# Two residual tiles instead of one, and the next tile's first norm during the feed-forward

**Profile.** How to read it: one execution, slowest core, us unless ns; L and a number is a source line. 1 busy time by engine, 2 the same in 40 slices (tenths; PEclk the granted TensorE clock), 3 DMA queues, 4 the chain that set the end, 5 groups by cost and what they waited for, 6 DMA issues and landing times.

```text
span 3718.9 us, 37677 instructions; the slowest of 8 cores (3692.3 to 3718.9 us)
## 1 busy us (share of the span) xinstructions
PE 2364.6 (64%) x11330; PEld 1135.1 (31%) x11330; DVE 1261.5 (34%) x2849; ACT 1062.1 (29%) x1881; POOL 377.9 (10%) x510
## 2 busy tenths in 40 slices
PE   0017389555885578573795558955785738955587
PEld 0003134222332234231342223422342413422233
DVE  0015621255213632146212552136322462125421
ACT  0014321253213422144312522134221433124321
POOL 2001210102001020011101020010200121010200
PEclk9998599777897789886897868977897868977789
DMA  9999334321343113410333203421234103432133
GB/s 151 111 106 149 58 120 153 102 75 36 126 145 109 40 71 130 167 63 25 125 131 124 75 18 140 149 109 40 94 110 164 64 23 125 144 112 75 52 120 113
DMA packets 93735, 376.11 MB, mean 101 GB/s; under 512 B 6670, under 2 KB 44258, under 8 KB 61794
## 3 DMA queue, kind: packets, MB, share of 16 engines
q1 hardware_dynamic: 56066, 337.38, 26.1%
q0 software_dynamic: 37472, 36.33, 9.6%
HBM read 393.23 MB, written 53.10 MB: 120 GB/s over the span
## 4 chain that ended last, share of the span: by engine, by line
PE 46%; DVE 21%; issue 15%; ACT 8%; DMA 4%; POOL 3%; DVEq 1%; ACTq 0%; POOLq 0%; SPq 0%
PE pf L343 44%; DVE cacc L478 7%; ACT xn L354 3%; POOL ptmp L415 2%; DMA xt<-x 2%; DVE xn L361 2%; DVE cacc L475 1%; DMA wslot<-sc_gb 1%; DMA out<-xt 1%; DVE htmp L606 1%; DVE hsm L589 1%; DVEq L88 1%; DVE xt L361 1%; PE pt L372 1%; ACT csil L487 1%
## 5 line engine op out<-in xcount | busy, mean ns | idle before, releaser
L343 PE MATMUL pf<-hT,wslot 128*128 128x512 bf16 x5120 | 1184.7, 389 | 38.0 <-ACT cbuf L469 12.5
L343 PEld LDWEIGHTS pf<-hT,wslot 128*128 128x128 bf16 x5120 | 508.7, 100 | 675.0 <-issue 108.9
L372 PE MATMUL pt<-ident_b,xn 128*128 128x128 bf16 x768 | 95.0, 305 | 436.4 <-DVE xn L361 360.0
L478 DVE SCALAR_TENSOR_TENSOR cacc<-cbuf,pcol,cacc 128x512 f32<-128x512 f32 x384 | 288.5, 751 | 40.9 <-DVE cacc L478 0.9
L354 ACT ACTIVATE xn<-xt 128x1024 bf16<-128x1024 f32 x96 | 101.4, 1056 | 631.7 <-DVE ssq L352 472.7
L343 PE MATMUL pf<-wslot,hT 128*128 128x512 bf16 (+1 forms) x1280 | 253.5, 340 | 27.4 <-ACT hT L375 11.7
L682 ACT ACTIVATE fsg<-pf 128x512 f32<-128x512 f32 x176 | 105.1, 597 | 472.6 <-PE pf L343 472.5
L343 PE MATMUL pf<-vaug,ktok 128*128 128x257 bf16 x240 | 82.6, 372 | 236.4 <-DVE htmp L606 157.1
L372 PEld LDWEIGHTS pt<-ident_b,xn 128*128 128x128 bf16 x768 | 75.3, 138 | 459.6 <-issue 458.5
L594 ACT ACTIVATE hjunk<-pf,hsm 128x256 bf16<-128x256 f32 x128 | 60.4, 472 | 384.4 <-DVE hsm L593 359.2
L573 POOL CAST Cbf<-Cst 128x514 bf16<-128x514 f32 x120 | 73.9, 615 | 865.4 <-DVE Cst L567 654.3
(11 more groups left out here) (115 smaller groups left out, 2886.9 us busy)
## 6 DMA issues: line engine op xcount, KB each, us to landing
wslot<-sc_wg SPq DMA_DIRECT2D x40, 1024.0 KB, 6.9
wslot<-sc_wu SPq DMA_DIRECT2D x40, 1024.0 KB, 5.2
wslot<-sc_qk SPq DMA_DIRECT2D x32, 1024.0 KB, 5.4
wslot<-sc_wd SPq DMA_DIRECT2D x32, 1024.0 KB, 6.2
xt<-x SPq DMA_DIRECT2D x8, 2048.0 KB, 8.5
wslot<-sc_v SPq DMA_DIRECT2D x16, 1024.0 KB, 10.6
wslot<-sc_o SPq DMA_DIRECT2D x16, 1024.0 KB, 4.9
wslot<-sc_wa SPq DMA_DIRECT2D x16, 1024.0 KB, 5.0
```

The lines of the kernel that those rows point to most:

```text
L343: ins = e.matmul(out_ap, lhsT=l, rhs=r, start=(first and i == 0), stop=(last and i == n - 1))
L372: ins = e.transpose(out=bk[:, i, :], in_=xn[:, cc, i * 128:(i + 1) * 128], identity=ident_b[:])
L478: P.op("dve", (lambda cb, ca, ft, jj: lambda e: e.scalar_tensor_tensor(out=ca[:], in0=cb[:, jj:jj + T], scalar=conv_col(jj, ft), in1=ca[:] ...
```

**Timings so far.**

| | before |
|---|---|
| median of 3 runs | 3720.45 us (3719.88 to 3978.17) |
| profiled execution, its time | 3720.52 us |
| profiled execution, span of the slowest core | 3718.9 us |
| spans of the 8 cores | 3692.3 to 3718.9 us |
| TensorE matmul busy | 2364.6 us (64%) |
| VectorE busy | 1261.5 us (34%) |
| ScalarE busy | 1062.1 us (29%) |
| GpSimd busy | 377.9 us (10%) |
| chain that ended last | PE 46%, DVE 21%, issue 15%, ACT 8%, DMA 4%, POOL 3% |

**Computes.**

```python
h = rms_norm(x, norm1_g)
z = h @ w_in
qk_pre, v, o_pre, i_pre, f_pre, pool_in, gate_pre = split(z)
q, k = split(silu(causal_depthwise_conv(qk_pre, conv_qk)))
hm = mlstm_chunkwise(q * 256 ** -0.5, k, v, i_pre + b_i, log_sigmoid(f_pre + b_f))
hm = hm * rsqrt(mean(hm * hm) + EPS)
y_a = (sigmoid(o_pre) * hm * mh_norm_g) @ w_branch_a
y_b = pool_mixer(pool_in, w_pool, pool_scale) @ w_branch_b
g_a, g_b = split(sigmoid(gate_pre + b_gate))
x = x + (g_a * y_a + g_b * y_b) @ w_out
h2 = rms_norm(x, norm2_g)
x = x + (silu(h2 @ w_gate) * (h2 @ w_up)) @ w_down
return rms_norm(x, final_norm_g)
```

**Change tried.** There are two residual buffers, taken in turn. The next tile's x is loaded after the second norm; its first norm is put between the up and the down projection, and its transposes between the two halves of the down projection. The squares of the norms go to a scratch tile of their own. To make room there are 4 weight slots instead of 5, and `csil`, `hjunk`, `sga` and `sgb` have one buffer instead of two.

```diff
-NSLOT = 5
+NSLOT = 4
...
-        xt = sb("xt", [128, NCH, D], F32)
+        xts = [sb(f"xt{i}", [128, NCH, D], F32) for i in range(2)]
+        sqj = sb("sqj", [128, D], BF16)
...
-        csil = [sb(f"csil{i}", [128, T], F32) for i in range(2)]
+        csil = [sb("csil0", [128, T], F32)] * 2
...
-        hjunk = [sb(f"hjunk{i}", [128, DH], BF16) for i in range(2)]
+        hjunk = [sb("hjunk0", [128, DH], BF16)] * 2
...
-        sga = [sb(f"sga{i}", [128, T], F32) for i in range(2)]
-        sgb = [sb(f"sgb{i}", [128, T], F32) for i in range(2)]
+        sga = [sb("sga0", [128, T], F32)] * 2
+        sgb = [sb("sgb0", [128, T], F32)] * 2
...
-        def rmsnorm(gain_d, dst, dkeys):
+        def rmsnorm(gain_d, src, skeys, dst, dkeys):
             load_gain(gain_d)
...
-                P.op("act", (lambda cc: lambda e: e.activation(out=xn[:, cc, 0:D], in_=xt[:, cc, :], func=AF.Square,
+                P.op("act", (lambda cc, src: lambda e: e.activation(out=sqj[:], in_=src[:, cc, :], func=AF.Square,
...
         for j in range(NT):
...
-            P.op("sp", (lambda r0: lambda e: e.dma_start(out=xt[:], in_=x_d[r0:r0 + T, :].rearrange("(c p) d -> p c d", p=128)))(r0),
-                 writes=xk, dsem=d_x)
-            rmsnorm(g1_d, lambda cc: xn[:, cc, 0:D], xnk)
-            to_feat(D, hT, "hT", DT)
+            xt = xts[j % 2]
+            xk = xkeys(j % 2)
+
+            def load_x(jj):
+                p_ = jj % 2
+                P.op("sp", (lambda rr, p_: lambda e: e.dma_start(out=xts[p_][:], in_=x_d[rr:rr + T, :].rearrange("(c p) d -> p c d", p=128)))(jj * T, p_),
+                     writes=xkeys(p_), dsem=d_xs[p_])
+
+            def norm1(jj):
+                rmsnorm(g1_d, xts[jj % 2], xkeys(jj % 2), lambda cc: xn[:, cc, 0:D], xnk)
+
+            if j == 0:
+                load_x(0)
+                norm1(0)
+                to_feat(D, hT, "hT", DT)
...
-            rmsnorm(g2_d, lambda cc: xn[:, cc, 0:D], xnk)
+            rmsnorm(g2_d, xt, xk, lambda cc: xn[:, cc, 0:D], xnk)
             to_feat(D, hT, "hT", DT)
+            if j + 1 < NT:
+                load_x(j + 1)
...
+            if j + 1 < NT:
+                norm1(j + 1)
             for hf in range(NHD):
+                if j + 1 < NT and hf == NHD - 1:
+                    to_feat(D, hT, "hT", DT)
                 banks = [nextF() for _ in range(NCH)]
...
-            rmsnorm(gf_d, lambda cc: xt[:, cc, :], xk)
+            rmsnorm(gf_d, xt, xk, (lambda xt: lambda cc: xt[:, cc, :])(xt), xk)
```

More of the change, by code:

```diff
@@ L271, in nextT @@
             return pT[i], f"pt{i}"
-        d_x = P.dma_sem("d_x"); d_out = P.dma_sem("d_out")
+        d_xs = [P.dma_sem("d_x0"), P.dma_sem("d_x1")]
+        d_outs = [P.dma_sem("d_out0"), P.dma_sem("d_out1")]
         d_slot = [P.dma_sem(f"d_slot{i}") for i in range(NSLOT)]
@@ L345, in mm_group, with xkeys @@
             P.op("pe", fn, reads=reads, writes=writes)
-        xk = [f"xt{cc}" for cc in range(NCH)]
         xnk = [f"xn{cc}" for cc in range(NCH)]
-        def rmsnorm(gain_d, dst, dkeys):
+        def xkeys(p):
+            return [f"xt{p}_{cc}" for cc in range(NCH)]
+        def rmsnorm(gain_d, src, skeys, dst, dkeys):
             load_gain(gain_d)
@@ L353, in rmsnorm @@
             for cc in range(NCH):
-                P.op("act", (lambda cc: lambda e: e.activation(out=xn[:, cc, 0:D], in_=xt[:, cc, :], func=AF.Square,
-                                                               accum_out=ssq[:, cc:cc + 1]))(cc),
-                     reads=[xk[cc], "ssq"], writes=[xnk[cc], "ssq"])
+                P.op("act", (lambda cc, src: lambda e: e.activation(out=sqj[:], in_=src[:, cc, :], func=AF.Square,
+                                                                    accum_out=ssq[:, cc:cc + 1]))(cc, src),
+                     reads=[skeys[cc], "ssq", "sqj"], writes=["sqj", "ssq"])
             P.op("act", lambda e: e.activation(out=rstd[:], in_=ssq[:], func=AF.Sqrt, bias=epsb[:, 0:1], scale=1.0 / D),
@@ L360, in rmsnorm @@
             for cc in range(NCH):
-                P.op("dve", (lambda cc: lambda e: e.scalar_tensor_tensor(out=dst(cc), in0=xt[:, cc, :], scalar=rstd[:, cc:cc + 1],
-                                                                         in1=g_bc[:], op0=ALU.mult, op1=ALU.mult))(cc),
-                     reads=[xk[cc], "rstd", "g_bc", dkeys[cc]], writes=[dkeys[cc]])
+                P.op("dve", (lambda cc, src: lambda e: e.scalar_tensor_tensor(out=dst(cc), in0=src[:, cc, :], scalar=rstd[:, cc:cc + 1],
+                                                                              in1=g_bc[:], op0=ALU.mult, op1=ALU.mult))(cc, src),
+                     reads=[skeys[cc], "rstd", "g_bc", dkeys[cc]], writes=[dkeys[cc]])
         def to_feat(src_w, dstT, dkey, ntile):
@@ L376, in to_feat @@
                      reads=[bkk], writes=[dkey])
+        store_toks = [None, None]
         for j in range(NT):
@@ L467, in qk_ftile @@
                 cb, ca, cs = cbuf[b], cacc[b], csil[b]
-                cbk, cak, csk = f"cbuf{b}", f"cacc{b}", f"csil{b}"
+                cbk, cak, csk = f"cbuf{b}", f"cacc{b}", "csil0"
                 P.op("act", (lambda bk, cb: lambda e: e.copy(out=cb[:, 3:3 + T], in_=bk[:, 0:T]))(bk, cb), reads=[bkk], writes=[cbk])
@@ L586, in head_front @@
                 sm, smk = hsm[b], f"hsm{b}"
-                hj, hjk = hjunk[b], f"hjunk{b}"
+                hj, hjk = hjunk[0], "hjunk0"
                 P.op("dve", (lambda bN, sm: lambda e: e.tensor_copy(out=sm[:, 4:5], in_=bN[:, DH:DH + 1]))(bN, sm), reads=[bNk, smk], writes=[smk])
@@ L646, in build @@
                     mm_group(bGb[:, 0:T], [(Wgb[:, k, cs_], hT[:, k, :]) for k in range(DT)], reads=["hT", wgbk], writes=[bGbk])
-                    b = dt % 2
+                    b = 0
                     P.op("act", (lambda bGa, b, dt: lambda e: e.activation(out=sga[b][:], in_=bGa[:, 0:T], func=AF.Sigmoid,
@@ L665, in build @@
                              reads=[MIXK, wk], writes=[bkk])
-                    P.op("dve", (lambda cc, bk, hf: lambda e: e.tensor_tensor(out=xt[:, cc, hf * CWD:(hf + 1) * CWD], in0=xt[:, cc, hf * CWD:(hf + 1) * CWD],
-                                                                               in1=bk[:, 0:CWD], op=ALU.add))(cc, bk, hf),
+                    P.op("dve", (lambda cc, bk, hf, xt: lambda e: e.tensor_tensor(out=xt[:, cc, hf * CWD:(hf + 1) * CWD], in0=xt[:, cc, hf * CWD:(hf + 1) * CWD],
+                                                                                   in1=bk[:, 0:CWD], op=ALU.add))(cc, bk, hf, xt),
                          reads=[bkk, xk[cc]], writes=[xk[cc]])
-            rmsnorm(g2_d, lambda cc: xn[:, cc, 0:D], xnk)
+            rmsnorm(g2_d, xt, xk, lambda cc: xn[:, cc, 0:D], xnk)
             to_feat(D, hT, "hT", DT)
+            if j + 1 < NT:
+                load_x(j + 1)
             for i, (f0, n) in enumerate(fch):
@@ L700, in build @@
                     bk, bkk = banks[cc]
-                    P.op("dve", (lambda cc, bk, hf: lambda e: e.tensor_tensor(out=xt[:, cc, hf * CWD:(hf + 1) * CWD], in0=xt[:, cc, hf * CWD:(hf + 1) * CWD],
-                                                                               in1=bk[:, 0:CWD], op=ALU.add))(cc, bk, hf),
+                    P.op("dve", (lambda cc, bk, hf, xt: lambda e: e.tensor_tensor(out=xt[:, cc, hf * CWD:(hf + 1) * CWD], in0=xt[:, cc, hf * CWD:(hf + 1) * CWD],
+                                                                                   in1=bk[:, 0:CWD], op=ALU.add))(cc, bk, hf, xt),
                          reads=[bkk, xk[cc]], writes=[xk[cc]])
-            rmsnorm(gf_d, lambda cc: xt[:, cc, :], xk)
-            tok = P.op("sp", (lambda r0: lambda e: e.dma_start(out=out_d[r0:r0 + T, :].rearrange("(c p) d -> p c d", p=128), in_=xt[:]))(r0),
-                       reads=xk, writes=["out_d"], dsem=d_out, store=True)
-        P.final_wait("sp", [tok])
+            rmsnorm(gf_d, xt, xk, (lambda xt: lambda cc: xt[:, cc, :])(xt), xk)
+            tok = P.op("sp", (lambda r0, xt: lambda e: e.dma_start(out=out_d[r0:r0 + T, :].rearrange("(c p) d -> p c d", p=128), in_=xt[:]))(r0, xt),
+                       reads=xk, writes=[f"out_d{j % 2}"], dsem=d_outs[j % 2], store=True)
+            store_toks[j % 2] = tok
+        P.final_wait("sp", [t_ for t_ in store_toks if t_ is not None])
         P.emit()
```

**Predicted.** The prediction took a serial chain between two tiles, not any engine, to bound the kernel there. From 3720 us, less 224 us at the boundaries, plus 24 us for the slots, it forecast 3520 us, range 3475 to 3575.

**After the run.** Change in run time: -5.3%.

| | before | after |
|---|---|---|
| median of all runs | 3723.31 us (10 runs) | 3517.66 us (9 runs) |
| ratio to before, 95% interval | | 0.9465 (0.9438 to 0.9491) |
| span of the slowest core, profiled | 3718.9 us | 3514.7 us |
| TensorE matmul busy | 2364.6 us (64%) | 2370.6 us (67%) |
| VectorE, ScalarE busy | 1261.5, 1062.1 us | 1264.7, 1062.2 us |

A forecast was written before the change was run, and what follows sets the result against it.

The forecast's parts named there:

- 224 us saved: Between tiles: 37 us sooner, less at most 4.7 us for transposes, gives 32 us at each of 7 boundaries.
- 24 us given back: Four weight slots instead of five remove the gate stage's load-ahead; 3 us a tile, most of it hidden.
- The chain, not an engine, bounds the boundary.: Between two tiles a serial chain, not any engine, sets the time; TensorE idles 38.27 us.
- The store and load are only a part.: The change takes store, load, first norm and transposes out of the boundary chain; no separate size for each.
- The first norm hides behind half of the down projection.: Next tile's norm needs about 13 us of ScalarE and VectorE, hidden by 88 down-projection matmuls lasting 19 us.
- The transposes cost at most 4.7 us.: Transposes, now inside the down-projection, count against the gain at each boundary, at most 4.7 us.
- The final norm is not hidden: Gate sums follow the final norm; TensorE stands until about 14 us, then 16 matmuls (3.4 us), last copy about 17 us.
- What follows the last pool copy moves with it.: After the pool inputs: the last copy's 37 us gain was counted at the boundary, without examining later work.
- Four slots cost 3 us a tile in the merge.: Each half refills all four slots at 5.0 us a load, mostly behind 28 matmuls; 24 us in all.
- The strongest fear: Gate stage loads exposed one after another, 4 x 5.0 us in two halves of 8 tiles: 320 us, about 3816 us.
- The single scratch buffers cost nothing.: Shared scratch buffers should cost nothing, as TensorE needs 6 us per use.

**Why the prediction was right.**

The main cause of the 5.35% is the serial chain between two tiles: final norm, store, load of x, first norm and transposes kept TensorE idle for 38.27 us at a boundary. The change takes all but the final norm out of that chain, and one wait of 8.34 us is left in its place. By the starts of TensorE's first instruction of each stage it saves 31.5 us at each of 7 boundaries, 220.7 us, and gives 22.3 us back in the gated merge. The forecast was 224 us saved, 24 us given back and 3520 us; measured were 3517.66 us.

- *The chain, not an engine, bounds the boundary.* Right. TensorE's matmuls took 2364.6 us before and 2370.6 us after, and no other engine had less to do; TensorE's waits for the norms fell from 360.0 to 102.0 us.
- *The store and load are only a part.* The forecast took the whole chain. With the load of x ahead but the first norm and transposes still behind the final norm, TensorE stood still 24.31 us and the kernel took 0.9837 of before; with the norm ahead too, 0.9465. So more than half of the gain comes from moving the norm.
- *The first norm hides behind half of the down projection.* Right: from 1032.39 to 1044.25 us beside matmuls that run until 1050.33.
- *The transposes cost at most 4.7 us.* They cost 3.2 us, the gap between the two halves.
- *The final norm is not hidden; the gate sums wait for it, and TensorE stands still until about 14 us after the last residual sum.* Right in mechanism: it went on after 12.4 us. The 16 matmuls behind took 5.93 us, not 3.4. So the last copy of the pool inputs came after 18.45 us (forecast 17), 35.3 us sooner than before; less 3.2 us for the transposes that is 32.1 us, where 32 was forecast. The mechanism was forecast; that the figures agree so closely is partly luck, as three small errors (in the wait, in these matmuls and in the transposes) nearly cancel.
- *What follows the last pool copy moves with it.* The forecast took this for granted and did not look there. A second chain runs there beside TensorE's own: GpSimd's window sums and VectorE's pooled sums, some 14 us, with a small sum (`ebl`) behind them that frees a matmul bank. It moved along: that sum came 65.0 us after the last residual sum before and 27.4 us after, and TensorE waited for it only 9.5 us in all before and 4.2 us after. But it had little slack: with the change the sum came less than 3 us before the matmuls that need its bank. With the final norm put between the gate sums and the pooled sums the wait of 8.34 us was gone, the waits for this sum rose to 64.8 us and those for an activation behind the norm's squares from 19.4 to 55.7 us, and the kernel took 0.9549 of before, slower than with the change as it stands. With the norm's scalings put behind the pooled sums the waits for this sum fell to 5.9 us, and two runs took 3485 and 3490 us. So on this point the forecast held without having been worked out.
- *Four slots cost 3 us a tile in the merge.* It is 2.8 us (22.3 us over 8 tiles). Four slots alone made the kernel before 0.59% slower and its merge 16.0 us longer; no run shows where the other 6.3 us come from. The strongest fear, that the loads would stand exposed one after another for 320 us, did not come about: TensorE waited 28.1 us for these weights in all, against 13.1 before.
- *The single scratch buffers cost nothing.* Right: alone, with the separate scratch for the squares, they gave 1.0002 of before (0.9977 to 1.0027).

The higher mean clock (0.831 to 0.848) is no second cause: TensorE's matmuls took no less time in all than before. Less idle time by itself gives the rise: in before the stretch from 1104.70 to 1142.80 us, in which TensorE waits, has a granted clock of 0.55, and 204.2 us at 0.55 taken out of 3718.9 us at 0.831 leave 0.847 (an estimate from these figures).

The way of reading is the one that the Trainium skill gives in "Perfetto Trace Analysis", section "Optimization Strategy": find the gaps on the engine in question and determine what blocks it. Here the gap and its releaser led to the right cause. But the releaser of a gap was only the last link of one chain: with the wait for the gate sums taken away, a chain beside it that had been nearly as long held TensorE instead.

**What to carry to other kernels.**

When one buffer holds a tile from load to store, write out the chain between the last matmul of a tile and the first of the next, link by link; double buffering pays for the load, but here most of the gain lay in putting the next tile's norm, too, ahead of the previous tile's last operations in each engine's program order. Before moving an operation off such a chain, look for the second chain that starts behind the same operation, here the pooled sums behind the final norm. One weight slot fewer cost 2 to 3 us a tile here, mostly as short waits for weights, so it was a cheap source of room.

**What the runs showed of the hardware.**

A wait of 8.34 us in the middle of a busy stretch cost more than itself here. Busy by stretch in after (stretch, length, PE, PEld, DVE, ACT and POOL busy, granted clock, DMA share, GB/s):

```profile
1073.40:1077.00 3.60, 3.58 (x21) 1.43 (x17) 0.20 (x2) 3.11 (x5) 0.00 (x0) 1.00 0.00 0
1077.00:1085.30 8.30, 0.00 (x0) 0.01 (x1) 5.95 (x7) 2.74 (x7) 5.44 (x4) 0.67 0.00 1
1085.40:1091.00 5.60, 5.60 (x16) 1.94 (x15) 1.72 (x5) 0.59 (x1) 3.41 (x5) 0.58 0.92 225
```

Before the wait the granted clock is 1.00, 2.4 GHz, and 16 matmuls take 3.61 us. Over the wait it is 0.67, and the 16 equal matmuls behind it run mostly at the lower level of 1.2 GHz (mean 0.58) and take 5.93 us, 2.3 us more. The Trainium skill states in "TensorE: Matmul & The Clock Gate", Part 1, "What's actually happening": "the default state is throttled, and activity releases the throttle." The trace agrees, with 0.58 behind the wait against 1.00 before it.

The same clock made the moved transposes cheaper. Before, behind the long wait, 32 of them took 4.05 us at a granted clock of 0.50 (first two rows, the wait and the transposes); after, between two stretches of matmuls, 1.91 us at 1.00 (third row):

```profile
1104.70:1142.80 38.10, 0.00 (x0) 0.00 (x0) 7.32 (x11) 11.07 (x19) 0.00 (x0) 0.55 0.45 158
1142.80:1147.60 4.80, 4.05 (x32) 3.10 (x32) 3.50 (x3) 3.04 (x3) 0.00 (x0) 0.50 0.00 0
```

```profile
1050.30:1053.50 3.20, 1.91 (x32) 1.62 (x30) 0.69 (x1) 2.45 (x3) 0.00 (x0) 1.00 0.63 200
```

VectorE and GpSimd took longer where they worked at once. At all 7 boundaries of after the four scalings of the final norm took 5.68 us, beside GpSimd at work on the pool inputs; with GpSimd idle they took 4.87 us, in before and in the two kernels with the final norm moved. GpSimd's small copies, 0.20 us before, took 1.19 us beside them (times on GpSimd are rough):

```profile
1079.57 1.19 POOL L422 COPY praw<-phalo 128x15 f32<-128x15 f32 x1 [157.55 <-ACT praw L414]
```
